# Picking expert rows by three bf16 parts instead of fp32 stationary tiles in the second layer of a diffusion trunk

**Profile.** The page is one execution under the profiler, slowest core; times in us unless marked ns, Lnnn a source line. Parts: engine busy times, 40 slices in busy tenths (PEclk is TensorE's granted clock), DMA queues, the critical chain, the costliest instruction groups (busy, mean ns, idle before and its releaser), DMA issues. The chain is left out here.

```text
span 1413.6 us, 14947 instructions
## 1 busy us (share of the span) xinstructions
PE 1170.2 (83%) x5927; PEld 720.3 (51%) x5927; DVE 499.9 (35%) x1063; ACT 368.6 (26%) x796; POOL 147.7 (10%) x242
## 2 busy tenths in 40 slices
PE   3399899979998929998999807989799779999991
PEld 0186454668886816443443306745587545444540
DVE  0425655453334382010110145665456540000003
ACT  1233444543223210010010124445544300000001
POOL 2111112330000000010000020212300000000001
PEclk9599999999999968999999958999899879999996
DMA  9512468221320029999999751368255759999982
GB/s 334 202 42 115 186 247 313 61 89 61 123 91 25 0 97 430 426 425 424 428 427 427 305 188 46 141 253 282 89 179 196 280 204 390 429 428 428 428 367 105
DMA packets 64974, 343.30 MB, mean 243 GB/s; under 512 B 12848, under 2 KB 14912, under 8 KB 45440
## 3 DMA queue, kind: packets, MB, share of 16 engines
q1 hardware_dynamic: 54288, 300.42, 53.4%
q0 software_dynamic: 10320, 40.78, 7.6%
q10 hardware_dynamic: 288, 1.05, 0.2%
HBM read 327.98 MB, written 14.25 MB: 242 GB/s over the span
## 5 line engine op out<-in xcount | busy, mean ns | idle before, releaser
L1401 PE MATMUL bank<-wslot,arena 128*64 128x512 f32 (+1 forms) x672 | 258.8, 604 | 6.4 <-DVE arena L2072 4.5
L1063 PE MATMUL bank<-rounded 128*128 128x512 f32 (+2 forms) x560 | 215.1, 384 | 21.9 <-DVE rounded L1730 12.9
L1064 PE MATMUL bank<-rounded 128*128 128x512 f32 (+2 forms) x560 | 213.2, 381 | 0.0
L1065 PE MATMUL bank<-rounded 128*128 128x512 f32 (+2 forms) x560 | 212.9, 380 | 0.0
L1736 DVE TENSOR_TENSOR rounded<-wslot,rounded 128x512 fp32r<-128x512 f32 (+1 forms) x176 | 115.8, 664 | 202.0 <-ACT rounded L1462 201.8
L1401 PE MATMUL bank<-arena 128*64 128x512 f32 (+1 forms) x416 | 183.9, 596 | 1.9 <-DVE arena L2072 1.2
L1462 ACT CAST rounded<-wslot 128x512 fp32r<-128x512 f32 (+1 forms) x176 | 104.4, 595 | 227.5 <-PE bank L1065 218.8
L1401 PEld LDWEIGHTS bank<-wslot,arena 128*64 128x64 f32 (+1 forms) x672 | 85.3, 148 | 110.9 <-issue 104.8
L1063 PEld LDWEIGHTS bank<-rounded 128*128 128x128 f32 x560 | 108.2, 193 | 45.1 <-DVE rounded L1730 11.7
L1065 PEld LDWEIGHTS bank<-rounded 128*128 128x128 f32 x560 | 107.9, 193 | 20.1
L1064 PEld LDWEIGHTS bank<-rounded 128*128 128x128 f32 x560 | 108.3, 193 | 19.2
(11 more groups left out here) (269 smaller groups left out, 1268.8 us busy)
## 6 DMA issues: line engine op xcount, KB each, us to landing
wslot<-in_w_mod SPq DMA_DIRECT2D x24, 2048.0 KB, 8.0
wslot<-in_w_expert_gate SPq DMA_DIRECT2D x15, 2048.0 KB, 14.8
wslot<-in_w_expert_down SPq DMA_DIRECT2D x14, 2048.0 KB, 22.7
wslot<-in_w_expert_up SPq DMA_DIRECT2D x13, 2048.0 KB, 17.8
wslot<-in_w_in SPq DMA_DIRECT2D x12, 2048.0 KB, 9.2
arena<-in_w_expert_gate SPq DMA_DIRECT2D x9, 2048.0 KB, 18.4
arena<-in_w_expert_up SPq DMA_DIRECT2D x9, 2048.0 KB, 19.0
arena<-in_w_expert_down SPq DMA_DIRECT2D x8, 2048.0 KB, 18.6
```

Source lines behind the costliest of these rows:

```text
L1063: pe.matmul(dst, hi(k, i), w_hi[:, 0:n], start=k == 0, stop=False)
L1064: pe.matmul(dst, lo(k, i), w_hi[:, 0:n], start=False, stop=False)
L1065: ins = pe.matmul(dst, hi(k, i), w_lo[:, 0:n], start=False, stop=k == kn - 1)
L1401: ins = pe.matmul(dst[rows, :], lhs[:, k, rows], rhs(w[half][0]), start=first, stop=last)
```

**Old kernel.**

| what | value |
|---|---|
| time, median of 3 runs | 1412.56 us (1412.22 to 1413.94) |
| time of the profiled execution | 1415.32 us |
| its span | 1413.6 us |
| TensorE matmul busy | 1170.2 us (83%) |
| VectorE busy | 499.9 us (35%) |
| ScalarE busy | 368.6 us (26%) |
| mean granted TensorE clock | 0.923 of full |

**Task.**

```python
def grouped_moe(h, w_router, router_bias, w_gate, w_up, w_down):
    scores = jax.nn.sigmoid(h @ w_router)
    ...                                     # each row is given two of the 16 experts, gates = its weights
    def expert(acc, xs):
        wg, wu, wd, g = xs
        y = (jax.nn.silu(h @ wg) * (h @ wu)) @ wd
        return acc + g[:, None] * y, None
    out, _ = lax.scan(expert, jnp.zeros_like(h), (w_gate, w_up, w_down, gates.T))
    return out
```

**Patch.** In layer 1 the first unit is still picked in fp32, with a one-hot matrix of 128 columns of its own. For the other seven turns each row tile is taken apart into three bf16 tiles whose sum is the fp32 value: ScalarE rounds the rows to bf16, VectorE subtracts, ScalarE rounds what is left, and VectorE subtracts again. The one-hot matrices of all units are written as bf16. A pick is then 8 x 2 x 3 = 48 bf16 products of 128x128 by 128x128, where it was 8 x 2 = 16 fp32 products (each stands as two matmul records in the trace). The new instructions of ScalarE and VectorE stand ahead of the barrier.

```diff
-        oh_all = [x[:, NL + j, :] for j in range(NL)]
+        oh_turn0 = [x[:, NL + j, 0:P] for j in range(NL)]
+        oh_all = [x[:, NL + j, P:P + E * P // 4].bitcast(BF16) for j in range(NL)]
+        thirds = [carve(2048 + 1536 * j, 1536).bitcast(BF16).rearrange("p (c k t) -> p c k t", c=3, k=KD) for j in range(NL)]
+        left = [carve(6144 + 1024 * j, 1024).rearrange("p (k t) -> p k t", k=KD) for j in range(NL)]
...
             for j in range(n):
-                ins = dve.tensor_tensor(oh_all[j].rearrange("p (e s) -> p e s", e=E),
...
+                ins = marks(oh_turn0[j], j, 2)
             ins.then_inc(S["oh0"], 1)
+            for j in range(n):
+                dve.wait_ge(s_third1, j + 1)
+                dve.tensor_tensor(left[j], htok[j].rearrange("p (t k) -> p k t", k=KD), thirds[j][:, 0],
+                                  ALU.subtract).then_inc(s_left, 1)
+            for j in range(n):
+                marks(oh_all[j], j, E)
+            for j in range(n):
+                dve.wait_ge(s_third2, j + 1)
+                dve.tensor_tensor(thirds[j][:, 2], left[j], thirds[j][:, 1], ALU.subtract).then_inc(s_thirds, 1)
...
                 pe.wait_ge(*S.at("oh0", 1))
-                pick_rows(0)
+                pick_first_rows()
...
+                def pick_rows(t):
+
+                    u = TURNS[l][t]
+                    pe.wait_ge(s_thirds, len(T))
+                    for k in range(KD):
+                        for j in range(len(T)):
+                            for c in range(3):
+                                ins = pe.matmul(bank[k // 4][:, (k % 4) * P:(k % 4 + 1) * P], thirds[j][:, c, k, :],
+                                                oh_all[j][:, u * P:(u + 1) * P], start=j == 0 and c == 0,
+                                                stop=j == len(T) - 1 and c == 2)
+                    ins.then_inc(S["xt"], 1)
...
+                if l:
+                    for j in range(len(T)):
+                        act.wait_ge(*S.at("h", NT + j + 1))
+                        act.copy(thirds[j][:, 0], htok[j].rearrange("p (t k) -> p k t", k=KD)).then_inc(s_third1, 1)
+                    for j in range(len(T)):
+                        act.wait_ge(s_left, j + 1)
+                        act.copy(thirds[j][:, 1], left[j]).then_inc(s_third2, 1)
                 barrier("act", act)
```

More of the change, by code:

```diff
@@ L267, in trunk @@
         s_ids = sem("experts_ranked")
+        s_third1 = sem("first_third")
+        s_left = sem("left_of_first_third")
+        s_third2 = sem("second_third")
+        s_thirds = sem("rows_in_thirds")
         s_sel = sem("router_select_made")
@@ L608, in route, with marks @@
             c = CAPS[S.l]
+            def marks(dst, j, m):
+                return dve.tensor_tensor(dst.rearrange("p (e s) -> p e s", e=m),
+                                         cst("iota")[:, 0:c].unsqueeze(1).to_broadcast([P, m, c]),
+                                         posm[:, j * E:j * E + m].unsqueeze(2).to_broadcast([P, m, c]), ALU.is_equal)
             for j in range(n):
-                ins = dve.tensor_tensor(oh_all[j].rearrange("p (e s) -> p e s", e=E),
-                                        cst("iota")[:, 0:c].unsqueeze(1).to_broadcast([P, E, c]),
-                                        posm[:, j * E:(j + 1) * E].unsqueeze(2).to_broadcast([P, E, c]), ALU.is_equal)
+                ins = marks(oh_turn0[j], j, 2)
             ins.then_inc(S["oh0"], 1)
+            for j in range(n):
[7 more added lines that the diff above has]
+                dve.tensor_tensor(thirds[j][:, 2], left[j], thirds[j][:, 1], ALU.subtract).then_inc(s_thirds, 1)
         def rank_experts(dve, lk):
@@ L1348, in _, with pick_first_rows @@
                 ins.then_inc(S["pos"], 1)
-                def pick_rows(t):
-                    u = TURNS[l][t]
+                def pick_first_rows():
                     for k in range(KD):
                         for j in range(len(T)):
-                            of = oh_all[j][:, u * P:(u + 1) * P] if l else oh_first[:, j, :]
+                            of = oh_turn0[j] if l else oh_first[:, j, :]
                             ins = pe.matmul(bank[k // 4][:, (k % 4) * P:(k % 4 + 1) * P], dealt(htok[j], k, KD), of,
```

**Outcome.** Run time stayed within half a per cent, down by 0.43%.

The changed kernel takes 1407.38 us (median of 4 runs, 1405.31 to 1407.83) against 1413.04 us before on the same chip: 5.7 us less, a ratio of 0.9957 with a 95% interval of 0.994 to 0.9974. In a second set of runs, beside the experiments, it took 1407.35 against 1414.42 us, a ratio of 0.995 (0.9936 to 0.9964).

The account below looks back on a forecast made before the run. It took TensorE and the DMA engines as both full in layer 1's expert turns, so only earlier loads help: 2.0 us from the barrier plus 2.0 from the hole, some 4 us, gives 1408.4 us, range 1404.5 to 1411.8.

Parts of the forecast that it names:

- its sign: Whole kernel: faster, likeliest 1408.4 us; chances faster by over 0.2% 0.72, within 0.2% 0.17, slower 0.11.
- its main mechanism: Layer 1's expert turns: loads already fill the stage, so what remains is what makes the loads start sooner.
- shorter picks would turn into waits for weights: Layer 1's seven later turns: 2 to 4 us given back each, 14 to 28 in all, nearly all becoming waits.
- the hole in the loads would mostly close: Loads around 1180 us: 2.2 us lost; a second pick 2 to 4 us shorter closes most, 2 us.
- the end of the barrier behind the first pick: Ahead of layer 1's turns: smaller one-hots bring the first pick and the barrier's end at 1148.05 2.0 us sooner.
- the chain of VectorE: Ahead of the barrier: four subtractions and two one-hots, 7.6 us from 1137.6, ending near 1145.5, inside the pick's end near 1146.
- the tail, from the last landing on, stays: End of the stage, after the last weight load lands: no change in time.
- The sum of 4 us: Whole kernel: 2.0 us from the barrier plus 2.0 us from the hole, giving 1408.4 us.
- The rival: Seven later picks: 0.246 us per bf16 product, 11.8 us a pick, 27 us added, about 1438 us; chance of slower 0.11.
- the case of a bound by TensorE: Expert turns under the rival: picks of 11.8 us leave TensorE alone bounding the turns, about 1438 us.

**Why the prediction was right in its sign and its main mechanism, and where it was too small.**

The main cause of the measured gain, 5.7 us in the first comparison and 7.1 in the second, is that the weight loads of layer 1's experts, which fill the DMA engines, start sooner and no longer stand still for 3.0 us behind the second pick; on top of it TensorE is granted 2.4 GHz in two short stretches where it had 1.2 GHz. The stretch from the end of routing to the last expert products became 7.6 to 7.7 us shorter in two traces of either kernel:

- the hole in the loads, a stretch in which the DMA engines had next to nothing to do, as the next load waited for the gate products behind the second pick: 2.95 us (from the first load into a slot used before to the last down products, 216.32 to 213.37 us);
- the one-hots: the first pick waits 1.85 us less, but TensorE stands idle behind it for 1.41 instead of 0.90 us: 1.34 us net;
- the clock in the first gate products: 1.68 us (8.77 us from their start to the first freed slot before, 7.09 after);
- the clock in the last down products: 1.70 us (8.83 against 7.13 us).

These 7.6 to 7.7 us lie within the intervals of both comparisons (3.7 to 8.5 us and 5.1 to 9.1 us). The medians hold more than this stretch: what runs ahead of it is the same in all kernels, and yet it ended anywhere from 1129.6 to 1132.0 us in the eight traces.

**That shorter picks would turn into waits for weights, as the DMA engines are as full as TensorE.** Right, and shown. Seven picks gave back 5.03 us each, 35 us in all, and the waits for weights rose from 2.6 to 30.0 us. With only the second pick in bf16 and the six later ones in fp32, the kernel took 1407.59 us, against 1407.35 for the whole change: those six bought nothing that these times resolve. (The traces put up to 1.6 us on them, in the last products' clock.) The loads ran at 428 to 430 GB/s before and after. By the Trainium skill (DMA: Bandwidth & Descriptors, "Where 436 GB/s comes from") the ports into SBUF have a ceiling of 435 GB/s, and of loads from HBM it says that the HBM side, about 358 GB/s, is the limit; the 428 GB/s of this trace, at a share of 1.01, come near the first figure and do not bear out the second.

**That the hole in the loads would mostly close with a shorter second pick, for 2 us.** Right in mechanism, too small: 2.95 us. The 2.2 us behind it were the lost DMA share of the two windows from 1178 to 1182 us. Their bytes tell more: 156 and 123 GB/s there, and the next window was not full either (columns: busy time of PE, PEld, DVE, ACT and POOL, then clock, DMA share, GB/s):

```profile
1182.00:1184.00 2.00, 2.00 (x12) 0.69 (x10) 0.00 (x0) 0.00 (x0) 0.00 (x0) 1.00 0.92 352
```

Against 428 GB/s the three windows lack an estimated 3.0 us. The hole closed wholly, as the pick became 5.03 us shorter, more than the hole was long. With the second pick alone back in fp32 the hole came back (DMA share 0.02 at 1176 to 1178 us), and the last load landed 216.3 us after the first issue into a used slot, against 213.2 in the changed kernel.

**That the end of the barrier behind the first pick would come 2.0 us sooner.** Too large by 0.7 us. The earlier one-hots gave 1.85 us, but the chain of VectorE was put at 7.6 us, "just inside" the pick's end (7.6 us from 1137.6 is 1145.2; the prediction wrote 1145.5), and takes 8.9: the two subtractions that read the fp32 rows with a step of eight elements take 1.97 us each (3.94 for two), those that read in order 1.18, and an operation that reads in order and writes fp32, as the slow ones do, 1.23. ScalarE's casts show it too, 2.06 against 1.04 us. So VectorE ends the barrier, not the pick. The Trainium skill (SBUF — State Buffer, "Door 1: The DMA port swizzle") says that an access which goes on to a new line of 16 bytes each time pays a penalty; a step of eight fp32 elements does, and the trace agrees with it, at 1.7 times on VectorE and 2.0 times on ScalarE.

**That the tail, from the last landing on, stays.** This is the step that failed, with the first gate products, whose clock was in no term of the sum. Before, the first gate products and the last down products both ran at first with the clock at 1.2 GHz (products at 1.06 us instead of 0.59), in both traces. In the changed kernel both groups ran at 2.4 GHz throughout, in both traces, and the last products took 7.13 us instead of 8.83. The sum of 4 us had only loads and barrier in it, which measured 4.3 us (2.95 + 1.34): that this is so close is luck, as one term was 0.95 us too small and the other 0.66 too large. The clock added 3.4. With the one-hots split alone the kernel took 1410.43 us, 4.0 faster, of which the trace gives 1.86 to the one-hots and 1.68 to the clock of the gate products: no shorter pick was needed for the latter. The last products have the full clock only in the kernels whose later picks are in bf16.

**The rival, that a bf16 product costs as much as one fp32 matmul record, 0.246 us, and the change loses.** It is 59 ns, so the case of a bound by TensorE did not come up.

What stays open is why the clock falls in one kernel's first gate products and not in another's. The idle time right before them does not decide it alone: it fell after 0.90 us in the kernel before and 1.82 with the second pick in fp32, and did not after 0.90 (one-hots split alone), 1.28 (second pick alone in bf16) and 1.41 us (changed). But the kernel before had also waited longer ahead of its first pick, 8.34 against 6.48 us. The two waits together were 9.2 and 8.3 us where the clock fell, and 7.4 to 7.9 us where it did not. That is a pattern in five kernels, which no run tested.

**What to carry to other kernels.**

Where one engine and the DMA engines are both full, ask which load starts later than it could, and shorten only the work that holds that slot: here one pick of seven. A signal given after the first unit's share of a preparation, and not after all of it, was worth 4.0 us with no other change (by the trace 1.9 for the earlier start and 1.7 for the clock). Where TensorE starts behind a wait, its first few microseconds at half clock are a term of their own, 1.7 us each time here, and a change of the waits can add or remove it.

**What the runs showed of the hardware.**

- A 128x128 by 128x128 bf16 product with its weight load takes 59 ns in a row of 48 at the full clock (2.85 us); an fp32 one 0.49 us (7.88 us for 16), 8.3 times as much. Three bf16 products for one fp32 product are thus 2.8 times faster.
- The fp32 pick did not get slower at half clock. The first one took 7.92 us with the clock at 1.2 GHz for more than half of it, the second one 7.88 us at 2.4 GHz; the weight loads into TensorE (PEld) filled its whole time. In the kernel before, by windows (length, busy time of PE, PEld, DVE, ACT and POOL; clock, DMA share, GB/s):

```profile
1142.00:1144.00 2.00, 2.00 (x10) 2.00 (x10) 0.00 (x0) 0.00 (x0) 0.00 (x0) 0.50 0.00 0
```

- Reading fp32 with a step of eight elements costs VectorE 1.97 us instead of 1.18 for 1024 columns, and ScalarE 2.06 instead of 1.04.
- With a wait in each turn the clock can fall in the middle of the stage too. In the changed kernel it did once in either trace, behind a wait of 3.68 us (products at 1.06 to 1.08 us, clock 0.50 from 1226 to 1230 us). No cost of it shows, as TensorE waits for weights again in the turns behind it:

```profile
1226.00:1228.00 2.00, 2.00 (x6) 0.67 (x7) 0.00 (x0) 0.00 (x0) 0.00 (x0) 0.50 1.02 432
1228.00:1230.00 2.00, 2.00 (x6) 0.54 (x4) 0.00 (x0) 0.00 (x0) 0.00 (x0) 0.50 1.02 434
```
